# An earlier weight half behind block 2's norms, and another order in the delta rule's preparation

**Trace summary.** One profiled execution on the slowest core, in us unless ns is written; L12 is line 12 of the kernel. 1 busy time (PEld: TensorE's weight loads), 2 busy tenths in 40 slices (PEclk: granted clock), 3 DMA queues, 4 the chain that ended last, 5 costly groups with the idle time before them and its releaser, 6 DMA issues.

```text
span 1244.2 us, 15603 instructions
## 1 busy us (share of the span) xinstructions
PE 1152.9 (93%) x5604; PEld 914.8 (74%) x5604; DVE 648.4 (52%) x1246; ACT 487.1 (39%) x814; POOL 492.5 (40%) x385
## 2 busy tenths in 40 slices
PE   6998999987898898899999988999799999989997
PEld 5776777655797676677777766887588888878886
DVE  4276887555673557366666666469443434320003
ACT  5356444374442434344433455443322222211124
POOL 4443332352313252433333142453444555534443
PEclk9999999987899999899999998999899999999999
DMA  8576565510130032434431221352233333332211
GB/s 169 137 151 143 124 134 129 143 34 1 43 94 1 22 119 77 124 109 144 142 126 35 68 68 34 103 152 68 68 101 101 98 83 89 101 102 71 98 68 68
DMA packets 114287, 116.32 MB, mean 93 GB/s; under 512 B 4817, under 2 KB 97191, under 8 KB 114228
## 3 DMA queue, kind: packets, MB, share of 16 engines
q1 hardware_dynamic: 98800, 86.58, 25.8%
q10 hardware_dynamic: 14212, 26.13, 6.8%
q0 software_dynamic: 1216, 2.83, 0.8%
HBM read 113.41 MB, written 2.12 MB: 93 GB/s over the span
## 4 chain that ended last, share of the span: by engine, by line
PE 77%; DVE 8%; issue 5%; ACT 4%; POOL 3%; DMA 1%; SPq 0%; ACTq 0%; DVEq 0%; POOLq 0%
PE bank L660 21%; PE bank L661 20%; PE bank L662 20%; POOL wlo L462 3%; PE bank L836 3%; PE bank L861 2%; PE bank L844 2%; PE bank L970 2%; PE bank L981 1%; DMA raw<-w_in 1%; ACT whi L1218 1%; PE bank L765 1%; PE bank L994 1%; DVE nhf L1670 1%; DVE att_qk L1733 1%
## 5 line engine op out<-in xcount | busy, mean ns | idle before, releaser
L462 POOL TENSOR_TENSOR wlo<-raw,whi 128x512 fp32r<-128x512 f32 x312 | 423.5, 1388 | 601.5 <-ACT whi L1218 601.5
L660 PE MATMUL bank<-h_hi,whi 128*128 128x512 f32 x984 | 407.5, 414 | 28.9 <-POOL wlo L462 16.6
L661 PE MATMUL bank<-h_lo,whi 128*128 128x512 f32 x984 | 390.2, 397 | 0.0
L662 PE MATMUL bank<-h_hi,wlo 128*128 128x512 f32 x984 | 389.3, 396 | 0.0
L660 PEld LDWEIGHTS bank<-h_hi,whi 128*128 128x128 f32 x984 | 189.2, 192 | 92.9 <-issue 37.8
L1218 ACT ACTIVATE whi<-raw 128x2048 fp32r<-128x2048 f32 (+1 forms) x79 | 150.1, 1900 | 183.3 <-PE bank L662 172.7
L662 PEld LDWEIGHTS bank<-h_hi,wlo 128*128 128x128 f32 x984 | 188.8, 192 | 41.5
L661 PEld LDWEIGHTS bank<-h_lo,whi 128*128 128x128 f32 x984 | 189.0, 192 | 40.2 <-issue 4.2
L1341 ACT ACTIVATE pT_a<-bank 128x256 f32<-128x256 f32 (+3 forms) x80 | 32.5, 406 | 196.6 <-PE bank L844 196.6
L660 PE MATMUL bank<-ffn_hi,whi 128*128 (+1 forms) x176 | 70.2, 399 | 4.1 <-DVE ffn_lo L1577 4.1
L1702 DVE SCALAR_TENSOR_TENSOR ada_acc<-ada_w,small,ada_acc 128x512 f32<-128x512 f32 x84 | 71.8, 854 | 0.4 <-DMA ada_w<-w_ada 0.4
(11 more groups left out here) (338 smaller groups left out, 1559.8 us busy)
## 6 DMA issues: line engine op xcount, KB each, us to landing
raw<-w_in SPq DMA_DIRECT2D x66, 512.0 KB, 5.7
ada_w<-w_ada ACTq DMA_DIRECT2D x96, 256.0 KB, 2.9
raw<-w_up SPq DMA_DIRECT2D x44, 512.0 KB, 4.8
raw<-w_down SPq DMA_DIRECT2D x22, 512.0 KB, 4.1
raw<-w_out SPq DMA_DIRECT2D x16, 512.0 KB, 4.4
x_tok<-x SPq DMA_DIRECT2D x4, 512.0 KB, 6.4
toe<-bias_rows POOLq DMA_DIRECT2D x8, 256.0 KB, 6.5
raw<-w_branch_swa SPq DMA_DIRECT2D x4, 512.0 KB, 3.5
```

What stands on the lines that cost most here:

```text
L462: ins = pool.tensor_tensor(wlo[s][:, c], raw[s][:, c], whi[s][:, c].bitcast(F32), ALU.subtract)
L660: pe.matmul(ps, wh, h_hi, start=start, stop=False)
L661: pe.matmul(ps, wh, h_lo, start=False, stop=False)
L662: return pe.matmul(ps, wl, h_hi, start=False, stop=stop)
```

**Old kernel.**

| what | value |
|---|---|
| runs | 1247.99, 1249.15, 1250.02 us |
| profiled execution's own time; its span | 1246.01 us; 1244.2 us |
| mean granted TensorE clock | 0.965 |
| TensorE (PE) busy | 1152.9 us, 93% of the span |
| VectorE (DVE), ScalarE (ACT), GpSimd (POOL) busy | 648.4, 487.1, 492.5 us |
| 276.74 to 286.28 us, the last norms of the delta rule: PE busy, DVE busy | 5.64, 9.28 of 9.54 us, clock 0.53 |
| 286.28 to 328.90 us, the four rounds: PE busy | 32.96 of 42.62 us |
| 470.00 to 501.20 us, behind norm 1 of block 2: PE busy | 24.03 of 31.20 us |
| 844.00 to 882.30 us, behind norm 2 of block 2: PE busy | 27.88 of 38.30 us |

**Computes.**

```python
# block 1: gated delta rule (4 heads of 128) beside a dilated attention (8 heads of 64)
h = rms_norm(x, norm_w); proj = h @ w_in
y_dn, y_att = deltanet_branch(...), dilated_attention_branch(...)
x = x + concat([y_dn, y_att]) @ w_out
# block 2: sliding-window and differential attention, then a convolutional FFN
h = _rmsnorm(x, norm1_g) * (1 + scale1) + shift1      # scale, shift, gate from silu(c) @ w_ada
proj = h @ w_in_2
x = x + gate1 * ((sigmoid(ga) * (out_a @ w_branch_swa) + sigmoid(gd) * (out_d @ w_branch_diff)) @ w_out_2)
h2 = _rmsnorm(x, norm2_g) * (1 + scale2) + shift2
x = x + gate2 * _conv_ffn(h2, w_up, conv_w, conv_b, w_down)
return _rmsnorm(x, final_g)
```

**Modification.** A second buffer for the growth factors (`egrow`) is added beside `state`, so that rounds alternate between the two. The decay subtraction of round c+1 (`tail_sub`) moves into round c, and ScalarE's exponential of the growth waits one round less. The transposes of A use bank 4 instead of bank 7 and wait only for the first of ScalarE's two groups of copies. `prod1` of the solve's first level waits for its own token's X alone, and the first of them moves into the last round. Eight gate steps move from the norms into the end of the dilated attention (`dil_steps`, `norm_steps`). The split of the first output weight half, `hi(N_S1)`, moves from between the norms' fourth and fifth rsqrt into the first round. In block 2 the third half's `hi` stands behind the fourth normed tile, and the shift's product with the weights (`weight_shift`) is done in two parts, one a residual tile earlier.

```diff
--- before.py
+++ after.py
@@ -196,6 +196,7 @@
         attnT = sb("dn_attnT", [P, TT, DN_H, P])
         Dk = [sb(f"dn_D{s}", [P, DN_H, P]) for s in range(2)]
         state = sb("dn_state", [P, DN_H, P])
+        egrow = [state, at("dn_egrow", [P, DN_H, P], offset=top[0] + 4096)[0]]
         ends.append(top[0])
         dn_end = top[0]
...
@@ -603,13 +604,13 @@
 
 
         FILL_N, FILL_T = N_S2 + 3, T_S2 + 6
-        dil_steps = lambda w: min(8 + 4 * (w + 1), 128)
-        norm_steps = lambda w: 130 + 2 * w if w < 8 else 144 + 3 * (w - 7) + w // 12
+        dil_steps = lambda w: min(8 + 4 * (w + 1), 136)
+        norm_steps = lambda w: 137 + w if w < 8 else 144 + 3 * (w - 7) + w // 12
         swa_steps = lambda w: min(4 * (w + 1), 128)
         diff_steps = lambda w: min(136 + 6 * (w + 1), 28 * KT)
 
...
@@ -922,9 +923,20 @@
                     head_sum(w - 1)
             head_sum(7)
 
-            brow(0)
             pe.wait_ge(S["nt_done"], 14)
             gate_steps(norm_steps, 8)
+            brow(0)
+
+            def prod1(l, c):
+                if l == 0:
+                    pe.wait_ge(S["dn_x"], c + 1)
+                    pe.wait_ge(S["dn_exp"], 3 + c % 2)
+                else:
+                    pe.wait_ge(S["dn_upd"], 4 * (l - 1) + c + 1)
+                for h in range(DN_H):
+                    mm = pe.matmul(bank[c % 2][:, h * P:(h + 1) * P], AT[:, c, h, :], X[:, c, h, :], start=True, stop=True)
+                mm.then_inc(S["dn_p1"], 1)
+
             for c in range(TT):
 
...
@@ -940,38 +952,30 @@
                     mm = pe.matmul(bank[6][:, h * P:(h + 1) * P], qkv[:, 4 + h, tok], qkv[:, h, tok], start=True, stop=True)
                 mm.then_inc(S["dn_prod"], 1)
 
+                if c + 1 < TT:
+                    grow(c + 1)
                 for b, f in ((4, 4), (7, 8)):
                     if c >= 1:
-                        pe.wait_ge(S["dn_kv"], 2 * c if b == 4 else 2 * c)
-                    if b == 7 and c >= 1:
-                        pe.wait_ge(S["dn_x"], c)
+                        pe.wait_ge(S["dn_x"] if b == 4 else S["dn_kv"], c if b == 4 else 2 * c)
                     for h in range(DN_H):
                         mm = pe.transpose(bank[b][:, h * P:(h + 1) * P], qkv[:, f + h, tok], ident)
                     mm.then_inc(S["dn_ktr"], 1)
-                if c + 1 < TT:
-                    grow(c + 1)
                 gate_steps(norm_steps, 9 + c)
                 if c + 1 < TT:
                     brow(c + 1)
+                else:
+                    prod1(0, 0)
 
                 pe.wait_ge(S["dn_at"], 2 * c + 1)
-                pe.wait_ge(S["dn_kv"], 2 * c + 2)
+                pe.wait_ge(S["dn_kv"], 2 * c + 1)
                 for h in range(DN_H):
-                    mm = pe.transpose(bank[7][:, h * P:(h + 1) * P], AT[:, c, h, :], ident)
+                    mm = pe.transpose(bank[4][:, h * P:(h + 1) * P], AT[:, c, h, :], ident)
                 mm.then_inc(S["dn_a"], 1)
-
-
-            def prod1(l, c):
-                pe.wait_ge(S["dn_x"] if l == 0 else S["dn_upd"], 4 if l == 0 else 4 * (l - 1) + c + 1)
-                if l == 0:
-                    pe.wait_ge(S["dn_dtb"], 4)
-                    pe.wait_ge(S["dn_xt0"], 8)
-                for h in range(DN_H):
-                    mm = pe.matmul(bank[c % 2][:, h * P:(h + 1) * P], AT[:, c, h, :], X[:, c, h, :], start=True, stop=True)
-                mm.then_inc(S["dn_p1"], 1)
 
             def prod2(l, c):
                 pe.wait_ge(S["dn_p1s"], 4 * l + c + 1)
+                if l == 0:
+                    pe.wait_ge(S["dn_xt0"], 2 * c + 2)
                 if l * 4 + c >= 2:
                     pe.wait_ge(S["dn_upd"], 4 * l + c - 1)
...
@@ -995,7 +999,8 @@
                 mm.then_inc(S["dn_xtr"], 1)
 
             for l in range(N_LVL):
-                prod1(l, 0)
+                if l >= 1:
+                    prod1(l, 0)
                 for c in range(TT):
                     if c + 1 < TT:
...
@@ -1368,14 +1373,11 @@
                 if j >= 4:
                     act.wait_ge(S["norm_done"], 8 + j - 3)
                 rsqrt(bank[2 + j % 4][:, :], nry4[j % 4][:, :], nryy4[j % 4][:, :], "rs_done")
-                if j == 3:
-                    hi(N_S1)
-
             for c in range(TT):
                 act.wait_ge(S["dn_dsub"], c + 1)
-                if c >= 1:
-                    act.wait_ge(S["dn_qd"], c)
-                act.activation(state[:, :, :], four(bank[c % 2][:, :]), ACT.Exp)
+                if c >= 2:
+                    act.wait_ge(S["dn_qd"], c - 1)
+                act.activation(egrow[c % 2][:, :, :], four(bank[c % 2][:, :]), ACT.Exp)
                 act.activation(tail[:, 4 * c:4 * c + 4], tail[:, 4 * c:4 * c + 4], ACT.Exp)
 
                 for h in range(DN_H):
@@ -1383,6 +1385,8 @@
                                          bias=gc[:, 4 * c + h:4 * c + h + 1], scale=-1.0)
                 link(ins)
                 act.activation(Dk[c % 2][:, :, :], Dk[c % 2][:, :, :], ACT.Exp, scale=-1.0).then_inc(S["dn_exp"], 1)
+                if c == 0:
+                    hi(N_S1)
 
                 act.wait_ge(S["bege_ready"], 1)
...
@@ -1455,12 +1459,14 @@
                     act.wait_ge(S["rms_hf"], before(tag, "hf") + kt + 1)
                     act.activation(hh[:, kt, :], nhf[kt % 2][:, :], ACT.Identity,
                                    bias=modc[:, shift + kt:shift + kt + 1]).then_inc(S["rms_hi"], 1)
+                    if kt == 3:
+                        hi(n + 1)
 
             norm_h("n1", 0, N_S2 + 1)
 
 
             for j in range(3):
-                if j >= 1:
+                if j == 2:
                     hi(N_S2 + j + 1)
                 for T in (T_S2 + 2 * j, T_S2 + 2 * j + 1):
                     t = T - T_S2
@@ -1536,7 +1542,8 @@
                 else:
                     evac(act, T, i)
                 act.activation(fg[s][:, :], fc[s][:, :], ACT.Gelu).then_inc(S["f_gelu"], 1)
-                hi(N_S5 + s + 2, i)
+                if not first:
+                    hi(N_S5 + s + 2, i)
                 if first:
...
@@ -1649,16 +1656,18 @@
                 dve.scalar_tensor_tensor(raw_l[:, kt, :], xT[:, kt, :], g[:, kt:kt + 1], raw_h[:, kt, :].bitcast(F32),
                                          op0=ALU.mult, op1=ALU.subtract).then_inc(S["raw_lo"], 1)
 
-            def weight_shift(n, shift):
-
-                dve.wait_ge(S[f"raw_full{n % 2}"], 32 * (n // 2 + 1))
-                link(dve.tensor_scalar(wshift[:, :], raw[n % 2][:, 0:256], modc[:, shift:shift + 1], None, ALU.mult))
-                for kt in range(1, KT):
+            def weight_shift(n, shift, kts):
+
+                if kts[0] == 0:
+                    dve.wait_ge(S[f"raw_full{n % 2}"], 32 * (n // 2 + 1))
+                    link(dve.tensor_scalar(wshift[:, :], raw[n % 2][:, 0:256], modc[:, shift:shift + 1], None, ALU.mult))
+                for kt in kts[kts[0] == 0:]:
                     ins = dve.scalar_tensor_tensor(wshift[:, :], raw[n % 2][:, 256 * kt:256 * kt + 256], modc[:, shift + kt:shift + kt + 1],
                                                    wshift[:, :], op0=ALU.mult, op1=ALU.add)
                     if kt < KT - 1:
                         link(ins)
-                ins.then_inc(S["w_shift"], 1)
+                    else:
+                        ins.then_inc(S["w_shift"], 1)
 
             def norm_h(tag, g, shift, raw_tiles):
...
@@ -1863,13 +1872,16 @@
                 dve.scalar_tensor_tensor(qkv[:, k, :], qkv[:, k, :], -0.5 * P ** -0.5 if k < 4 else -0.5, nryy4[j % 4][:, :],
                                          op0=ALU.mult, op1=ALU.mult).then_inc(S["norm_done"], 1)
 
+            def tail_sub(c):
+                four_c = slice(4 * c, 4 * c + 4)
+                dve.wait_ge(S["dn_grow"], c + 1)
+                last = four(bank[c % 2][:, :])[:, :, P - 1:P].rearrange("p h o -> p (h o)")
+                dve.tensor_tensor(tail[:, four_c], last, gc[:, four_c], ALU.subtract).then_inc(S["dn_dsub"], 1)
+
+            tail_sub(0)
             for c in range(TT):
                 four_c = slice(4 * c, 4 * c + 4)
                 tok = slice(c * P, (c + 1) * P)
-                dve.wait_ge(S["dn_grow"], c + 1)
-                last = four(bank[c % 2][:, :])[:, :, P - 1:P].rearrange("p h o -> p (h o)")
-                dve.tensor_tensor(tail[:, four_c], last, gc[:, four_c], ALU.subtract).then_inc(S["dn_dsub"], 1)
-
                 dve.wait_ge(S["dn_exp"], c + 1)
                 if c == 0:
                     dve.tensor_tensor(bege, beta, egc, ALU.mult).then_inc(S["bege_ready"], 1)
@@ -1880,12 +1892,14 @@
                 dve.wait_ge(S["dn_prod"], c + 1)
                 dve.tensor_tensor(AT[:, c], four(bank[5][:, :]), attnT[:, c], ALU.mult).then_inc(S["dn_at"], 1)
                 dve.wait_ge(S["dn_at"], 2 * c + 1)
+                if c + 1 < TT:
+                    tail_sub(c + 1)
```

(20 more changed lines are left out.)

**Predicted.** Where the change acts, hand-overs were taken to bound the kernel, not TensorE's throughput. Block 2's 9 us, the norms' 5 and the rounds' and products' 7, minus 4 for gate steps and 1 for collisions, gave 1233 us, range 1225 to 1242.

**After the run.** Faster: a run takes 2.3% less time than it did.

The changed kernel takes 1221.45 us (median of 4 runs, 1220.68 to 1221.85), against 1249.59 us (median of 4 runs, 1247.99 to 1251.21): 28.1 us less, a ratio of 0.9774 with a 95% interval of 0.9757 to 0.9791. The profiled execution took 1221.85 us and its span is 1220.1 us.

What follows compares the result with a forecast made beforehand.

Steps and rivals of the forecast that it cites:

- Block 2: Behind block 2's two norms: TensorE's waits for weights, its clock and the shift's passes together give about 9 us.
- VectorE's norm end 4 us later: In block 2's norms: GpSimd running beside the second half slows VectorE, so the norm ends about 4 us later.
- TensorE's first wait for weights: Behind block 2's norms: about 1 us of the 5.12 us wait and 3 to 4 of the 8.01 us gained.
- The clock: TensorE behind block 2's norms: restarts at the lower clock after its waits; about 1 us gained behind each.
- The shift's four passes: Before block 2's last residual tile: about 1.8 us leaves the path; TensorE's own wait there about 1.5 us, twice.
- GpSimd beside the norm: Block 2's norms, second half: VectorE's h_lo pass takes 1.78 us beside GpSimd against 0.75 us alone.
- The rounds and the first products: Delta rule's preparation: 5 us gained in the four rounds, 2 us by products that begin before the last round ends.
- VectorE's wait of 4.36 us for the transposes of A: In one round of the delta rule: a wait of the kind the new order shortens; 5 us taken for the rounds.
- The early products: At the end of the delta rule's rounds: products that begin before the last round ends give 2 us.
- The norms and the moved gate steps: Delta rule's norms and end of block 1's attention: 5 us gained in the former, 4 us charged in the latter.
- eight gate steps: Moved into the end of block 1's attention: 24 matmuls, about 5.6 us, charged 4 us as TensorE has short waits.
- ScalarE's split of the first output weights: Between the delta rule norms' fourth and fifth rsqrt: 1.91 us, VectorE loses 5.30 us; moving it gains about 5 us.

**Why the prediction was wrong.**

The time fell by 28.1 us, and 16 were forecast. The direction and the places of the gain were right; the sizes were too small, and in the rounds the wait that carried the gain was not the one that had been priced. There is no single cause. Three parts of the change carry the time: putting block 2's part back alone cost 11.4 us (1232.88 us), putting the rounds' order back alone cost 11.7 us (1233.10 us), and putting both changes of the delta rule's norms back cost 6.9 us (1228.36 us).

**Block 2, forecast 9 us, measured 11.4 us (12.8 us between the traces).** The forecast let VectorE's norm end 4 us later, since GpSimd now works beside it, and therefore counted only about 1 us of TensorE's first wait for weights and 3 to 4 us of the second as gained. The step that failed is this delay. From the last residual tile to the last h_lo pass (VectorE's making of the low part of a normed tile) the norm took 26.0 us instead of 23.2 in norm 1 and 26.5 instead of 23.9 in norm 2, 2.8 and 2.6 us more. So more of the waits went: before, TensorE stood 0.42 and 5.12 us in norm 1 and 1.10 and 8.01 us in norm 2, and afterwards 2.93 and 3.32 us. These are the rows of before:

```profile
491.61 0.50 PE L660 MATMUL bank<-h_hi,whi 128*128 128x512 f32 x1 [0.42 <-DVE h_lo L1674]
...
869.98 0.50 PE L660 MATMUL bank<-h_hi,whi 128*128 128x512 f32 x1 [1.10 <-DVE h_lo L1674]
```

The clock was forecast as 1 us behind each norm, and once both sides are counted it came near that. Before, after the waits of 5.12 and 8.01 us, the third half (the third weight block behind the norm) ran at half speed for its first part. By the matmul rows its 48 matmuls took 13.5 and 13.9 us (501.20 to 514.67, 882.43 to 896.35); afterwards they took 11.1 us each at a clock of 1.00. That is 2.4 and 2.9 us. The Trainium skill, "TensorE: Matmul & The Clock Gate", in its part on the clock gate, calls the lower level the default and says that activity releases it; the trace agrees, with a clock of 0.82 and 0.78 over the halves that followed the long waits. The new waits for normed tiles, 2.93 and 3.32 us, also lower the clock, and what runs slowly then is the rest of the second half. Its last 18 matmuls took 5.6 us from the first start to the last (482.28 to 487.88, 853.67 to 859.30) and 4.1 us before (491.61 to 495.68, 869.98 to 874.03). That takes 1.5 and 1.6 us back and leaves 0.9 and 1.3 us. The shift's four passes gave 1.8 us in each norm, where 1.5 were forecast.

**GpSimd beside the norm.** That it would slow VectorE was right, but only some of VectorE's operations were slowed. While GpSimd worked from 846.66 to 852.40 us, an h_lo pass took 1.39 us and an nhf pass (the scaling of a residual tile) 1.63 us instead of 0.75 each, but the two products that read one operand from a PSUM bank took 1.42 us together, as fast as before. These are their rows of before, when GpSimd stood still:

```profile
866.54 1.42 DVE L2061 TENSOR_TENSOR mA<-bank,nry 128x512 f32<-128x512 f32 x2
867.99 0.49 DVE L2063 TENSOR_SCALAR mA<-mA,small 128x512 f32<-128x512 f32 x1
```

The Trainium skill, "SBUF — State Buffer", section "Who interferes with whom", says that a VectorE instruction with two SBUF inputs contends with a GpSimd instruction that reads SBUF, and that one with at most one SBUF input does not, outside the modes that use both of VectorE's ports; the trace agrees, with 1.42 us for the pair beside GpSimd. One SBUF operand alone did not always spare a pass: the addition to mA in place, the second row, took 1.11 us beside GpSimd instead of 0.49. Why is not shown.

**The rounds and the first products, forecast 7 us, measured 11.7 us (8.8 us between the traces).** The forecast gave 5 us to the rounds and named VectorE's wait of 4.36 us for the transposes of A as the kind that gets shorter. That is the step that failed. The waits of this kind summed to 7.15 us before and 5.87 us after, only 1.3 us less. The wait that carries the gain was put at nothing: at the head of every round VectorE subtracted the decay, then stood 2.45 us for ScalarE's exponentials.

```profile
295.71 0.69 DVE L1888 TENSOR_TENSOR dn_qkv<-bank,mats 128x512 f32<-128x512 f32 x1 [2.79 <-PE bank L960]
...
300.50 0.69 DVE L1876 TENSOR_TENSOR dn_D<-dn_D,mats 128x512 f32<-128x512 f32 x1 [2.46 <-ACT dn_D L1385]
...
313.51 0.69 DVE L1876 TENSOR_TENSOR dn_D<-dn_D,mats 128x512 f32<-128x512 f32 x1 [2.45 <-ACT dn_D L1385]
...
321.84 0.69 DVE L1876 TENSOR_TENSOR dn_D<-dn_D,mats 128x512 f32<-128x512 f32 x1 [2.45 <-ACT dn_D L1385]
```

These are rows of before. The subtraction of the next round now comes a round earlier, and rounds two to four wait 0, 0 and 0.36 us there, 7.0 us less in all. With the old order put back these waits of 2.45, 4.36 and 2.17 us (the last one for the first products) came back in the trace. The rounds alone gave 7.8 us between the traces (42.7 to 34.9 us). The early products gave 1 us on top by the solve, half of the 2 us forecast; why not more is not shown. TensorE's clock was low at this entry in both traces (0.72 before from 326.47 to 336.45 us, 0.80 after from 319.05 to 327.70 us).

**The norms and the moved gate steps, forecast 5 minus 4, that is 1 us; measured 6.9 us (4.7 us between the traces).** The forecast took 5 us as gained when ScalarE's split of the first output weights leaves the norms, and 4 us as lost when eight gate steps, 24 matmuls, move from the norms to the end of the attention. Two steps of this failed. The gate steps cost the end of the attention 2.5 us, not 4. And the two moves were priced as independent, a gain for the one and a cost for the other, though they act on the same wait. The split waits for a tile that TensorE finishes, and the gate steps make TensorE late. With the split put back alone that wait was 1.85 us, with both put back 3.91 us; VectorE then lost 3.09 and 5.29 us. Each put back alone cost 2 us, within the spread of the times, and in the traces less than 0.5 us by the solve. Together they cost 6.9 us in the timed runs; of that the trace shows 3.3 us by the solve, and most of the rest is a lower clock in unchanged work, so about 3 us is what the two moves are shown to be worth. The split is also not free where it went: with it back in the norms, the rounds took 39.68 instead of 41.53 us.

**What no part of the change explains.** In the two profiles two stretches of unchanged work are 1.6 us shorter each after, by the clock alone, and the untouched first stretch is 4.8 us longer (131.59 and 136.40 us). These belong to single executions. They are a reason why times of parts are uncertain by some us here, and why the 2 us of the split alone and of the steps alone are not read as effects.

**What stays open.** The second growth buffer was not tried by itself. In the trace after, ScalarE writes the third round's growth at 302.26 us, and VectorE's last read of the one before ends at 302.38 us; in the second and fourth rounds the read had ended before the write began (294.30 and 295.37 us, 310.87 and 311.55 us). So the order of the steps, and not the second buffer, is likely to carry the rounds; that is argued and not shown. The parts of the new order, the early subtraction, the other bank and the early products, were not undone one by one either.

**What to carry to other kernels.**

A wait of TensorE can cost twice, its own length and the slower matmuls behind it. Price both, and price them also for the shorter wait that replaces it: here the long waits had cost 2.4 and 2.9 us of clock, and the shorter ones still cost about 1.5 us each. When two moves act on the same hand-over, undo them singly and together: by the solve each alone cost less than 0.5 us in its trace here, both together 3.3 us. For a loop of small steps over several engines, add up the waits of a whole round rather than the longest one of one round: here the 2.45 us that every round had weighed more than the 4.36 us of one.

**What was unexpected of the hardware.**

The same wait did not always lower the clock. In the output projection TensorE waited 1.78 us for GpSimd before and 1.77 us after, and went on with the same matmuls; these are the rows of the two timelines, before and after.

```profile
443.70 0.50 PE L660 MATMUL bank<-h_hi,whi 128*128 128x512 f32 x1 [1.78 <-POOL wlo L462]
...
445.24 0.63 PE L662 MATMUL bank<-h_hi,wlo 128*128 128x512 f32 x1
```

```profile
434.96 0.50 PE L661 MATMUL bank<-h_hi,whi 128*128 128x512 f32 x1 [1.77 <-POOL wlo L463]
...
436.23 0.39 PE L663 MATMUL bank<-h_hi,wlo 128*128 128x512 f32 x1
```

Before, the L662 matmul took 0.63 us and the stretch lost 1.6 us at a clock of 0.77; after, the same matmul (L663) took 0.39 us at 1.00. Of the eight traces (the two kernels and the six experiments) two show this loss, and in the first units of the differential attention six show a loss of 1.6 us or more. The Trainium skill, "TensorE: Matmul & The Clock Gate", in its part on the clock gate, says that what the gate looks at runs free of the kernel, so that equal work may meet it at another point; the trace agrees so far as the same wait with the same work met both clocks, 0.77 and 1.00.
